# Norm weights of the first layer loaded to all partitions by DMA, in place of TensorE's broadcast products

### What does this kernel compute?

```python
def layer_norm(x, g, b):
    mu = jnp.mean(x, -1, keepdims=True)
    var = jnp.mean(jnp.square(x - mu), -1, keepdims=True)
    return (x - mu) * lax.rsqrt(var + LN_EPS) * g + b

for i in range(DEPTH):                                   # DEPTH = 2
    ...
    y = jnp.concatenate([mix, mem_o], axis=-1) @ w_out[i]
    x = layer_norm(DN_ALPHA * x + y, ln_mix_g[i], ln_mix_b[i])
    f = peer(x, peer_w_q[i], peer_keys[i], peer_u[i], peer_v[i])
    x = layer_norm(DN_ALPHA * x + f, ln_ffn_g[i], ln_ffn_b[i])
```

### What was edited?

For units 0 and 1, `norm_vectors` of the first norm is left out. The gain and shift vectors, written out for 128 partitions in DRAM by the host's layout, are loaded by SyncE's queue: gain (1 MB) and half of the shift (0.5 MB) once the third output chunk has been issued, into R; the other half of the shift (0.5 MB) behind the second query chunk's load, into MIX. VectorE applies them to whole rows of X, once the second tile has been turned, in three instructions for each tile. ScalarE's writing of the scores, which goes into the same part of R, waits for that. Units 2 and 3 and the norms behind the experts stay as they were. (Two new semaphores and the entry in the list of inputs are left out of the diff.)

```diff
--- before.py
+++ after.py
@@ -27,7 +27,7 @@
 LEVELS = (2, 4, 8, 16, 32)
 SMALL = 977
 
-def build(nc, x, x_turned, mem_turned, gdn_chunks, sb_chunks, kv_chunks, out_chunks, query_chunks, small, norms_in,
+def build(nc, x, x_turned, mem_turned, gdn_chunks, sb_chunks, kv_chunks, out_chunks, query_chunks, small, norms_in, wide_norms,
           peer_u, peer_v, out):
     _, S, D = x.shape
     DEPTH = out_chunks.shape[0]
@@ -57,6 +57,7 @@
     RESIDUAL_WITH_MEMORY, RESIDUAL_BESIDE_QUERIES = 1, 2
     QUERY_ORDER = ((0, 1, 2, 3), (2, 3, 0, 1))
     LATE = (NOUT - 2, NOUT - 1)
+    WIDE_UNITS = (0, 1)
     PLAN, LOADS, USER, FIRST, LAST = {}, {}, {}, [], []
     BANK_OF, USES, IN_RING = [], [0] * BANKS, []
     STAGE, STAGE_OF, WEIGHT, TAIL = [""], [], [], [None]
@@ -239,7 +240,7 @@
             if i == 1:
                 for j in range(4):
                     plan("xT", u, 1, 1, j)
-            if i >= 2:
+            if i >= 2 and u not in WIDE_UNITS:
                 plan_vectors(0, u, (2 * i - 4, 2 * i - 3))
         LAST.append(len(PLAN))
         plan("score", u, 0, 0)
@@ -417,6 +418,7 @@
             return ([half_bank(a, i).rearrange("p (t m) -> p t m", t=TU) for i in (0, 1)],
                     [half_bank(a, i).rearrange("p (m t) -> p m t", m=2) for i in (2, 3)])
 
+        wide_gain, wide_shift = R[:, 0:D], (R[:, D:D + 1024], MIX[:, 2048:3072])
         s_sb = [R[:, 1024 * t:1024 * t + 1024].rearrange("p (g n) -> p g n", g=8) for t in range(TU)]
         s_wk = R[:, 2048:3072].rearrange("p (g n) -> p g n", g=8)
         hot = [R[:, 2048 + 512 * i:2560 + 512 * i].rearrange("p (h k i) -> p h k i", h=PH, k=TOPK) for i in range(2)]
@@ -573,6 +577,22 @@
                 src = spill[f] if UNITS[u][0] else xr[:, TU * f:TU * f + TU, :]
                 sp.dma_start(X[:, TU * f:TU * f + TU, :], src).then_inc(x_landed, 16)
 
+            def wide_vectors(u):
+
+                l, f = UNITS[u]
+                full(sp, "ms", u, MH - 1)
+                if l == 0:
+                    sp.wait_ge(o_gated, HQ * (f + 1))
+                else:
+                    full(sp, "later", u, H - 1, f)
+                sp.dma_start(wide_gain, wide_norms[0, l]).then_inc(wide_landed, 16)
+                sp.dma_start(wide_shift[0], wide_norms[1, l][:, 0:1024]).then_inc(wide_landed, 16)
+
+            def last_wide_vector(u):
+
+                full(sp, "out", u, LATE[1], TU - 1)
+                sp.dma_start(wide_shift[1], wide_norms[1, UNITS[u][0]][:, 1024:D]).then_inc(wide_landed, 16)
+
             def put_away(u):
 
                 f = UNITS[u][1]
@@ -595,6 +615,10 @@
                     if UNITS[u][0]:
                         sp.wait_ge(spilled, 16 * (UNITS[u][1] + 1))
                     own_rows(u)
+                if name[0] == "out" and name[2] == 2 and name[1] in WIDE_UNITS:
+                    wide_vectors(name[1])
+                if name[0] == "qry" and name[2:] == (1, 1) and name[1] in WIDE_UNITS:
+                    last_wide_vector(name[1])
                 if name == ("out", 0, 2):
                     sp.dma_start(X[:, TU:NT, :], xr[:, TU:NT, :]).then_inc(x_next_landed, 16)
                 if name == ("out", HALVES - 1, 2):
@@ -1456,6 +1480,8 @@
                 tile_turned(u, 1)
                 query(u, 0, 2)
                 query(u, 0, 3)
+                if u in WIDE_UNITS:
+                    act.wait_ge(wide_read, WIDE_UNITS.index(u) + 1)
                 scores(u, 0)
                 query(u, 1, 0)
                 query(u, 1, 1)
@@ -1786,6 +1812,20 @@
                     for t in tile or range(TU):
                         a = X[:, t0 + t, D // 2 * i:D // 2 * (i + 1)]
                         dve.tensor_scalar(a, a, mv[:, t, 0:1], rstd[:, t, 1:2], ALU.subtract, ALU.mult).then_inc(hat_made, 1)
+
+            def final_wide(u):
+
+                t0 = TU * UNITS[u][1]
+                for t in range(TU):
+                    for j in range(4):
+                        experts_full(dve, "xT", u, 1, t, j)
+                    a = X[:, t0 + t, :]
+                    if t == 0:
+                        dve.wait_ge(wide_landed, 16 * 3 * (WIDE_UNITS.index(u) + 1))
+                    link(dve.tensor_tensor(a, a, wide_gain, ALU.mult))
+                    dve.tensor_tensor(a[:, 0:1024], a[:, 0:1024], wide_shift[0], ALU.add)
+                    ins = dve.tensor_tensor(a[:, 1024:D], a[:, 1024:D], wide_shift[1], ALU.add)
+                    link(ins, wide_read if t == TU - 1 else None)
 
             def final_chunk(kind, u, c):
 
@@ -1966,8 +2006,11 @@
                 (deltanet if l % 2 == 0 else stick_breaking)(u)
                 memory_attention(u)
                 out_projection(u)
-                for c in range(4):
-                    final_chunk(0, u, c)
+                if u in WIDE_UNITS:
+                    final_wide(u)
+                else:
+                    for c in range(4):
+                        final_chunk(0, u, c)
                 queries(u, range(TU) if u + 1 < len(UNITS) else (0,))
                 if u == RESIDUAL_WITH_MEMORY:
                     experts.rest(u - 1)
@@ -1991,7 +2034,7 @@
             for c in range(4):
                 norm_chunk(1, last_unit, c, 1)
 
-_INS = ['x', 'x_turned', 'mem_turned', 'gdn_chunks', 'sb_chunks', 'kv_chunks', 'out_chunks', 'query_chunks', 'small', 'norms',
+_INS = ['x', 'x_turned', 'mem_turned', 'gdn_chunks', 'sb_chunks', 'kv_chunks', 'out_chunks', 'query_chunks', 'small', 'norms', 'wide_norms',
         'peer_u', 'peer_v']
 
 
@@ -2023,6 +2066,7 @@
     turned = [a[n].reshape(depth, d // P, P).transpose(2, 0, 1).reshape(P, -1)
               for n in ('ln_mix_g', 'ln_mix_b', 'ln_ffn_g', 'ln_ffn_b')]
     out['small'] = np.concatenate([conv, wba, keys, *rows, a['gdn_onorm'][0][:, None], *turned], axis=1)
+    out['wide_norms'] = np.stack([np.broadcast_to(a[n][:, None, :], (depth, P, d)) for n in ('ln_mix_g', 'ln_mix_b')])
     out['norms'] = np.concatenate([a[n].reshape(-1, 256) for n in ('ln_mix_g', 'ln_mix_b', 'ln_ffn_g', 'ln_ffn_b')])
     return out
```

More of the change, by code:

```diff
@@ L479, in build @@
         hat_made = sem("hat_made")
+        wide_landed = sem("wide_landed")
+        wide_read = sem("wide_read")
         cdiff_made = sem("cdiff_made")
```

### Where does the old version spend its time?

The page is one execution under the profiler, slowest core; times in us unless marked ns, Lnnn a source line. Parts: engine busy times, 40 slices in busy tenths (PEclk is TensorE's granted clock), DMA queues, the critical chain, the costliest instruction groups (busy, mean ns, idle before and its releaser), DMA issues. The chain is left out here.

```text
span 2833.5 us, 28952 instructions
## 1 busy us (share of the span) xinstructions
PE 2342.6 (83%) x11684; PEld 1937.6 (68%) x11684; DVE 1665.8 (59%) x2394; ACT 570.8 (20%) x1060; POOL 732.4 (26%) x553
## 2 busy tenths in 40 slices
PE   7999999999678779896998668949997987067788
PEld 7888888888566667795887557948886776023233
DVE  1233321275888875664667777756687668665552
ACT  0422221213222221211023211210342120010101
POOL 1000000011322231301434443113343332434441
PEclk9999999999898889998999879979998998589998
DMA  4421214466876777956999989648999895779996
GB/s 184 151 90 60 90 53 179 155 237 239 340 296 259 268 268 289 393 186 238 376 407 403 390 329 418 259 176 355 401 399 392 319 406 228 271 322 422 379 422 235
DMA packets 93748, 799.38 MB, mean 282 GB/s; under 512 B 10352, under 2 KB 10416, under 8 KB 10544
## 3 DMA queue, kind: packets, MB, share of 16 engines
q0 software_dynamic: 73728, 536.90, 47.7%
q1 hardware_dynamic: 19888, 260.62, 23.5%
HBM read 789.09 MB, written 8.39 MB: 281 GB/s over the span
## 5 line engine op out<-in xcount | busy, mean ns | idle before, releaser
L1898 DVE CUSTOM_DVE_ANT_0 UR<-UR,X 128x2048 f32<-128x2048 f32 x256 | 587.6, 2298 | 300.1 <-DMA UR<-in_peer_u,idx 279.2
L654 POOL DMA_INDIRECT VR<-in_peer_v,idx x256 | 371.4, 1451 | 1180.2 <-DVE VR L1922 954.2
L654 POOL DMA_INDIRECT UR<-in_peer_u,idx x256 | 350.0, 1367 | 888.5 <-DVE gate L1888 578.1
L1922 DVE SCALAR_TENSOR_TENSOR VR<-VR,coef 128x2048 f32<-128x2048 f32 x186 | 437.1, 2350 | 148.2 <-DMA VR<-in_peer_v,idx 139.5
L1131 PE MATMUL acc<-VR,diag 128*128 128x512 f32 x512 | 243.7, 625 | 163.8 <-issue 83.4
L701 PE MATMUL banks<-XT,W 128*128 128x256 f32 x1472 | 325.2, 383 | 3.3 <-ACT XT L1212 3.3
L701 PEld LDWEIGHTS banks<-XT,W 128*128 128x128 f32 x1472 | 281.7, 192 | 45.8 <-issue 7.4
L1131 PEld LDWEIGHTS acc<-VR,diag 128*128 128x128 f32 x512 | 97.6, 199 | 305.3 <-issue 246.8
L709 PE MATMUL banks<-W,MIX 128*128 128x256 f32 x1128 | 258.3, 392 | 30.9 <-DMA W<-in_out_chunks 19.9
L709 PEld LDWEIGHTS banks<-W,MIX 128*128 128x128 f32 x1128 | 221.5, 197 | 67.3 <-issue 35.4
L774 PE MATMUL acc<-XT,W 128*128 128x256 f32 x1024 | 265.9, 407 | 0.0
(11 more groups left out here) (333 smaller groups left out, 2819.4 us busy)
## 6 DMA issues: line engine op xcount, KB each, us to landing
W<-in_gdn_chunks SPq DMA_DIRECT2D x28, 2048.0 KB, 8.8
W<-in_sb_chunks SPq DMA_DIRECT2D x28, 2048.0 KB, 12.0
W<-in_out_chunks SPq DMA_DIRECT2D x32, 1536.0 KB, 10.2
W<-in_query_chunks SPq DMA_DIRECT2D x24, 2048.0 KB, 9.3
W<-in_kv_chunks SPq DMA_DIRECT2D x8, 2048.0 KB, 8.2
X<-in_x SPq DMA_DIRECT2D x3, 2048.0 KB, 11.1
UR<-in_peer_u,idx POOLq DMA_INDIRECT x256, 11.3
VR<-in_peer_v,idx POOLq DMA_INDIRECT x256, 10.1
```

What stands on the lines that cost most here:

```text
L654: pool.indirect_dma_start(ring[:, n % RING, :], None, rows, bass.IndirectOffsetOnAxis(idx[:, u % 2, t, s:s + 1], 0)).then_inc(landed[n % R ...
L1898: dve.tensor_tensor_reduce(a, a, X[:, TU * UNITS[u][1] + k // SLOTS, :], 1.0, 0.0, ALU.mult, ALU.add, hdot[:, gi, k % GROUP:k % GROUP + 1] ...
L1922: dve.scalar_tensor_tensor(out=a, in0=a, scalar=c, in1=VR[:, m % RING, :], op0=ALU.mult, op1=ALU.add).then_inc(v_freed[m % RING], 1)
```

### How long did it take before?

| | |
|---|---|
| median of three runs (2822.05 to 2830.43) | 2825.74 us |
| the profiled execution's own time | 2835.48 us |
| its span | 2833.5 us |
| mean granted clock of TensorE | 0.919 |
| TensorE matmuls busy | 2342.6 us, 83% |
| VectorE busy | 1665.8 us, 59% |
| ScalarE busy | 570.8 us, 20% |
| GpSimd busy | 732.4 us, 26% |
| moved by DMA | 799.38 MB, mean 282 GB/s |

### Did it help?

Run time stayed within half a per cent, down by 0.31%.

| | before | after |
|---|---|---|
| median, 14 runs of each | 2824.89 us | 2815.42 us |
| lowest to highest | 2817.43 to 2834.11 us | 2808.68 to 2826.68 us |
| profiled execution's own time, span | 2835.48, 2833.5 us | 2821.20, 2819.3 us |
| TensorE matmuls busy | 2342.6 us, x11684 | 2332.3 us, x11620 |
| VectorE busy | 1665.8 us | 1664.1 us |

The ratio is 0.9969, 95% interval 0.9957 to 0.9981: 0.31% or 8.8 us (5.4 to 12.1) less. The forecast was 2815 us.

What follows compares the result with a forecast made beforehand. TensorE was taken to bound unit 0's query stage, with DMA engines full in unit 1. Gains of 7 us in unit 0 and 7.3 less about 4 in unit 1, 10 to 11 of 2825.74 us, gave 2815 us, range 2806 to 2828.

Steps and rivals of the forecast that it cites:

- TensorE bounds unit 0's queries, and 7.3 us come off there: Unit 0's query stage: TensorE busy 69.71 of 72.00 us; dropping two 3.65 us halves of broadcast products removes 7.3 us.
- VectorE only waits there, 17.25 and 5.97 us for the products, and is done well ahead of the scores: Unit 0's query stage: VectorE's work stays about even, can begin about 546 us and be done near 556 us.
- The loads cost nothing in unit 0 and about 3.9 us, up to 7, in unit 1: Added loads, 2 MB per unit: stall under 1 us in unit 0; 3.9 us, up to 7, lost on TensorE in unit 1.
- 7.3 us come off unit 1, because the products stand ahead of the scores: Unit 1: same count of matmuls, so 7.3 us removed ahead of the score products that routing, then the first gathers, wait for.
- The sum, 10 to 11 us, reaches the end: Whole kernel: 7 us from unit 0 plus 7.3 less about 4 from unit 1, kept since later units follow in order.
- The way to the other side: Unit 1: loads delay every later output chunk and the gathers, some 8 us twice, about 2828 us; slower by over 0.3%: 0.08.

### Why was the prediction right, and where its reasons were short?

The kernel took 2815.42 us in place of 2824.89 us, a ratio of 0.9969 (0.9957 to 0.9981); 2815 us had been forecast, with faster by over 0.3% as the likeliest outcome. That the number was met to half a microsecond is luck in part, and so is the side of 0.3% on which it fell, as the interval goes from 0.19 to 0.43%. The main cause is that TensorE lost 7.3 us of broadcast products in each of units 0 and 1, at places where its time sets the pace, less a stall of some 3.7 us that the added loads cause in unit 1. With products of the same number and size put back ahead of the scores, and all else of the change kept, the kernel took 2830.76 us, ratio 1.0008 (0.9985 to 1.0030): the gain was gone.

- *TensorE bounds unit 0's queries, and 7.3 us come off there.* Right. From the first row pass of unit 0's norm to the first gates of its routing, the kernel before took 71.6 us, the changed one 65.8, and four other kernels without the products ahead of the scores 64.7 us. The changed kernel with the products put back took 71.6 us again. So the gain is 5.8 to 6.9 us, where 7 had been said. It is less than the 7.3 us of the products since TensorE now waits 0.56 us for ScalarE's copy of the last query product, and in the changed kernel's profiled execution also 0.81 us for a query chunk. The change for unit 0 alone gave a ratio of 0.9972 (0.9953 to 0.9991).
- *VectorE only waits there, 17.25 and 5.97 us for the products, and is done well ahead of the scores.* Right: these waits were no gain in themselves, as VectorE kept its early passes in the run with the products put back. In the changed kernel they began even earlier than forecast, at 535.6 us for the first tile, not at 546 us: each tile waits for its own transposes only, not for the second tile's; nothing hung on it.
- *The loads cost nothing in unit 0 and about 3.9 us, up to 7, in unit 1.* Right. TensorE was busy for all of the 20 us behind the loads in unit 0, and from the output projection's start to the first row pass unit 0 took 79.3 to 80.4 us with and without them. In unit 1, where the DMA engines had been busy 99% of the time from 1130 to 1190 us, TensorE's wait for the next output chunk rose from 0.36 to 3.70 us; in the four other kernels with the loads there it was 4.95 to 5.29 us. From the output projection's start to the first row pass the three kernels with no such loads in unit 1 took 95.4 to 96.0 us and the five with them 99.1 to 99.9 us: 3.7 us on the mean. With the loads left out (and with them gain and shift of the rows) the wait was 0.61 us. The last 0.52 million bytes, behind the second query chunk, had been given no price: VectorE waited 3.08 us for them in unit 1, but the stretch from the first row pass to the gates of the second tile took 100.5 us with them and 101.2 us without any of the loads. The Trainium skill, on its page "Perfetto Trace Analysis", section "Roofline", puts the ceiling of a core's 16 DMA engines at about 435 GB/s; the trace agrees, with 425 GB/s at a share of 1.01 from 1100 to 1130 us before the change and 406 GB/s at 1.00 from 1130 to 1190 us after it.
- *7.3 us come off unit 1, because the products stand ahead of the scores.* The amount was nearly right, the reason fell short. The stretch from unit 1's first row pass to the gates of its second tile shrank by 8.6 us, from 109.1 to 100.5, though the part of it ahead of the last scores can differ by 5 us between executions of the same program. But it isn't the place ahead of the scores that counts: put back behind the last scores, the products cost as much (2835.86 us, ratio 1.0025, 1.0005 to 1.0045), although TensorE waits over 21 us for VectorE soon after. That wait is no slack: the way from unit 1's last scores to those gates grew from 30.9 to 38.2 us with them. VectorE itself waits for a 0.22 us exponential on ScalarE, which runs that only after the second eviction (copy out of PSUM) of the memory's keys, and so after TensorE. That link is there in the kernels before and after the change too, where VectorE waits 8.02 and 8.03 us for this exponential. With the exponential one eviction earlier and the products still there, VectorE's wait fell from 15.32 to 1.50 us, the way to the gates took 24.4 us, and the kernel took 2818.64 us, ratio 0.9971 (0.9954 to 0.9988). The Trainium skill, on its page "PSUM — Partial Sum Buffer", section "Engine vs sequencer instructions", says that ScalarE's queue is strictly first in, first out. The traces agree: the exponential began 0.50 us after the start of the 0.60 us eviction ahead of it, at 1274.04 us in the changed kernel, though VectorE had handed over all that it does before it and waited from 1266.33 us.
- *The sum, 10 to 11 us, reaches the end.* Right. By stretches it is 5.8 less 3.1 plus 8.6 = 11.3 us by the first two profiles, against 8.8 us (5.4 to 12.1) by the ratio. What follows unit 0's second norm is the same in all eight kernels that were profiled and took from 1485.7 to 1503.7 us, which is why the end shows it less sharply. The way to the other side, with every later output chunk delayed and the gathers too, some 8 us twice, did not come about: the output projection of unit 1 and its norm took 3.7 us more in all. Why unit 1's stretch shrank by 1 to 2 us more than its products took was not tried; VectorE's two waits of 5.67 and 4.57 us there, for the products and for ScalarE, went down to one of 2.31 us.

### What carries over to other kernels?

A long wait of one engine for another is slack only if the engine waited for doesn't, further back, wait for the first: follow it one step more, through the program order of the engine between them, before work is moved in front of it. Bytes added to a stretch whose DMA engines are already full cost their time at the full rate (here 1.57 million bytes at a share of 0.99: 3.9 us by the sum and 3.7 us measured), while the same bytes in a stretch with a share of 0.69 left TensorE busy throughout. And a short operation that another engine is waiting for should not stand behind an eviction that waits for TensorE: with the products put back behind the scores, moving one exponential by one place took about 15 us off, more than all of the change studied here. Without these products VectorE's wait for it is 8.03 us and not 15.32, so there it could be worth 8 us at most, an estimate from that wait that was not tried.

### What did the runs show that had not been expected?

- A wait of over 21 us on TensorE kept its length (21.68, 21.92, 21.82 and 21.62 us) whether TensorE had 7.2 us more or less to do before it, as the whole chain moved with TensorE.
- Moving ScalarE's 0.22 us exponential ahead of one eviction of 0.60 us took 13.8 us off the way from the scores to the gates (38.2 to 24.4 us), and 0.54% off the time, in a kernel with 7.2 us of products between the two.
- An unchanged stretch, unit 1's projection and mixer, took 440.0 to 449.6 us in six kernels and so varied by more than the whole effect studied. Shorter ones near the change carried the proof: unit 0's from the first row pass to the gates, unit 1's output projection, and unit 1's from the last scores to the gates, which took 30.9 us in six kernels out of eight and differed just where TensorE's or ScalarE's order behind the scores had been changed.
